# Expert results packed by counts, stored from GpSimd's queue; four direct experts instead of six; no weight loads for idle spares

**Profile.** One profiled execution on the slowest core, in us unless ns is written; L12 is line 12 of the kernel. 1 busy time (PEld: TensorE's weight loads), 2 busy tenths in 40 slices (PEclk: granted clock), 3 DMA queues, 4 the chain that ended last, 5 costly groups with the idle time before them and its releaser, 6 DMA issues.

```text
span 2018.8 us, 35387 instructions; the slowest of 8 cores (1997.2 to 2018.8 us)
## 1 busy us (share of the span) xinstructions
PE 1685.4 (83%) x11754; PEld 948.5 (47%) x11754; DVE 957.9 (47%) x1776; ACT 814.3 (40%) x1350; POOL 439.6 (22%) x469
## 2 busy tenths in 40 slices
PE   5897857867989769588889999999894999998688
PEld 1343312334545436454346666666442555554643
DVE  3586845662433213266754454453355343322375
ACT  2331246432212112156657777776232222222163
POOL 0002023313211332444300100000002111231455
PEclk9898969987999879799889999999997999999799
DMA  8999999888999999838999999999017699999742
GB/s 163 175 112 112 138 129 128 198 178 213 259 266 272 222 237 268 266 125 112 114 118 113 129 119 116 115 113 127 7 42 239 210 311 308 293 323 271 245 150 110
DMA packets 90435, 360.66 MB, mean 179 GB/s; under 512 B 13523, under 2 KB 14163, under 8 KB 67968
## 3 DMA queue, kind: packets, MB, share of 16 engines
q0 software_dynamic: 45120, 190.25, 59.2%
q1 hardware_dynamic: 44544, 166.88, 25.6%
q10 hardware_dynamic: 576, 1.05, 0.2%
HBM read 421.66 MB, written 160.96 MB: 289 GB/s over the span
## 4 chain that ended last, share of the span: by engine, by line
PE 65%; DMA 10%; DVE 8%; issue 7%; ACT 7%; POOL 1%; SPq 1%; DVEq 0%; ACTq 0%; another core or an unknown queue 0%; POOLq 0%
PE ps L1104 15%; PE ps L1117 7%; PE ps L2172 5%; DMA ysd<-ysb 5%; PE ps L593 4%; PE ps L1935 4%; PE ps L1892 3%; PE ps L610 3%; PE ps L2291 3%; PE ps L2238 2%; PE ps L2268 2%; PE ps L2196 2%; PE ps L1084 2%; DMA h<-xT 2%; PE ps L2243 2%
## 5 line engine op out<-in xcount | busy, mean ns | idle before, releaser
L1104 PE MATMUL ps<-xTT,ring 128*128 128x384 bf16 (+1 forms) x2304 | 374.0, 325 | 42.0 <-DMA ring<-w_moe,ov 14.7
L1104 PEld LDWEIGHTS ps<-xTT,ring 128*128 128x128 bf16 x2304 | 222.9, 102 | 192.3 <-issue 63.0
L2342 ACT ACTIVATE pt<-ps,cst_s 128x512 bf16<-128x512 f32 (+1 forms) x352 | 196.1, 587 | 82.3 <-PE ps L2243 48.7
L1576 DVE TENSOR_TENSOR hdn<-ps,sgs 128x384 bf16<-128x384 f32 (+1 forms) x144 | 75.1, 527 | 270.9 <-PE ps L1104 218.7
L1117 PE MATMUL ps<-ring,hdn 128*128 128x512 bf16 x800 | 179.7, 381 | 4.2 <-DVE hdn L1576 4.2
L1216 ACT ACTIVATE sgs<-ps 128x384 f32<-128x384 f32 (+1 forms) x144 | 66.4, 468 | 234.4 <-PE ps L1104 185.6
L523 POOL DMA_DIRECT2D w<-w_moe x78 | 40.5, 521 | 508.2 <-PE ps L2243 205.7
L1935 PE MATMUL ps<-xgC,wpg 128*128 128x512 bf16 x512 | 125.4, 389 | 15.8 <-DVE xgC L2012 14.0
L1587 DVE COPY ysb<-ps 128x512 f32<-128x512 f32 x100 | 69.2, 692 | 143.1 <-DMA ysd<-ysb 56.3
L1226 ACT COPY ysb<-ps 128x512 f32<-128x512 f32 x100 | 58.6, 586 | 193.9 <-PE ps L1117 107.4
L593 PE MATMUL ps<-xgA,w 128*128 128x512 bf16 x512 | 122.7, 395 | 8.9 <-DVE xgA L502 6.5
(11 more groups left out here) (272 smaller groups left out, 2707.7 us busy)
## 6 DMA issues: line engine op xcount, KB each, us to landing
w<-w_moe POOLq DMA_DIRECT2D x78, 1024.0 KB, 31.9
ring<-w SPq DMA_DIRECT2D x78, 1024.0 KB
ysd<-ysb SPq DMA_DIRECT2D x90, 512.0 KB
ring<-w_moe POOLq DMA_DIRECT2D x18, 1024.0 KB, 27.6
ysd<-zt SPq DMA_DIRECT2D x4, 2048.0 KB, 127.4
xr<-xrow SPq DMA_DIRECT2D x32, 256.0 KB, 2.8
yT<-h SPq DMA_DIRECT2D x32, 256.0 KB
h<-xT SPq DMA_DIRECT2D x28, 256.0 KB, 13.8
```

Source lines behind the costliest of these rows:

```text
L1104: mm = T.matmul(PS[b][:, 0:n], lhsT=wsl(l, e, j, k, hc * 128, 128), rhs=xTT[:, m % 2, k, 0:n], start=k == 0, stop=k == NC8 - 1)
L1576: V.tensor_tensor(out=hdn[:, mi % 2, hc, 0:n], in0=PS[psr.slot('gu', l, e, hc, 1)][:, 0:n], in1=sgs[:, sgsr.slot(l, e, hc), 0:n], op=ALU.m ...
L2342: ex = A.activation(out=pt_[:, s, a:z], in_=PS[psr.slot('s', hh, i)][:, a:z], func=AF.Exp, bias=cst[:, CO['ab'] + hh * 17 + d:CO['ab'] + h ...
```

**Timings so far.**

| | before |
|---|---|
| time, median of 3 runs | 2026.78 us (2009.30 to 2099.74) |
| profiled execution, its own time | 2019.82 us |
| its span, slowest of 8 cores (core 3) | 2018.8 us (the cores: 1997.2 to 2018.8) |
| PE busy (matmul) | 1685.4 us, 83% |
| DVE, ACT, POOL busy | 957.9, 814.3, 439.6 us |
| queue q0 (GpSimd's): output, share of 16 DMA engines | 190.25 MB, 59.2% |
| queue q1 (SyncE's): output, share of 16 DMA engines | 166.88 MB, 25.6% |
| DMA issues | w16 casts x78 of 1 MB; w16 loads x78 of 1 MB; direct weights x18 of 1 MB; ysd zeroes x5, 9.5 MB |

**Computes.**

```python
def moba_attention(xn, w_qkv, q_gain, k_gain, w_o): ...   # block-sparse attention, 8 heads of 128
def conformer_conv(xn, ...): ...                          # pointwise, causal depthwise conv of 31, pointwise

def hier_moe(xn, w_group, b_group, w_router, b_router, w_gate, w_up, w_down):
    B, S, D = xn.shape
    xf = xn.reshape(-1, D)                                               # (T,D)
    g_prob = jax.nn.softmax((xf @ w_group + b_group).astype(jnp.float32), axis=-1)   # (T,G)
    g_w, g_idx = lax.top_k(g_prob, 1)                                    # (T,1)
    e_logits = jnp.einsum('td,gde->tge', xf, w_router) + b_router      # (T,G,E)
    e_logits = jnp.take_along_axis(e_logits, g_idx[:, :, None], axis=1)[:, 0].astype(jnp.float32)  # (T,E)
    e_prob = jax.nn.softmax(e_logits, axis=-1)
    e_w, e_idx = lax.top_k(e_prob, EXPERT_TOPK)                          # (T,2)
    e_w = e_w / jnp.sum(e_w, axis=-1, keepdims=True)
    weights = g_w * e_w                                                  # (T,2)
    expert_id = g_idx * EXPERTS_PER_GROUP + e_idx                        # (T,2)
    combine = jnp.sum(jax.nn.one_hot(expert_id, N_EXPERTS, dtype=jnp.float32) * weights[..., None],
                      axis=1).astype(xn.dtype)                           # (T,NE), 2 nonzeros per row
    y = jnp.zeros_like(xf)
    for e in range(N_EXPERTS):
        hdn = jax.nn.silu(xf @ w_gate[e]) * (xf @ w_up[e])
        y = y + combine[:, e:e + 1] * (hdn @ w_down[e])
    return y.reshape(B, S, D)

def reference(x, p, ...):          # x (8, 2048, 1024) float32, two layers, 16 experts with hidden 512
    h = x
    for i in range(DEPTH):
        xn = rms_norm(h, g_mix[i])
        mix = conformer_conv(xn, ...) if i % 2 == 0 else moba_attention(xn, ...)
        h = h + mix
        h = h + hier_moe(rms_norm(h, g_ffn[i]), moe_w_group[i], moe_b_group[i], moe_w_router[i],
                         moe_b_router[i], moe_w_gate[i], moe_w_up[i], moe_w_down[i])
        ple_gate = jax.nn.sigmoid(rms_norm(h, g_ple[i]) @ ple_w_gate[i])
        h = h + ple_gate * (p[i] @ ple_w_proj[i])
    return h
```

**Modification.** The results in `ysd` are packed: expert e begins at the sum of the counts of the experts ahead of it (`off`), the tensor has 4096 rows, and each result tile is stored by an indirect DMA of GpSimd with the row numbers `yrow`; rows beyond an expert's count get a number out of bounds and are skipped. Nothing is zeroed. SyncE's queue keeps only the weight loads, one after another as ring slots come free. Four experts of layer 0 are direct instead of six, so two more are cast in stage A, and the order `seq` is another. A spare pass that no expert needs gets row numbers out of bounds for its weights too, so that they are skipped. In GpSimd's program the stores of an expert stand ahead of the direct weights that are issued in the same step, the direct part of a spare's weights comes one step later, and the stores of the last expert stand ahead of the loads of `wpg`, `wpp` and `ptb`. The last expert's stores are no longer in two halves.

```diff
--- before.py
+++ after.py
@@ -23,7 +23,7 @@
 XROWS = CAP + 128
 NBR = 3
 NSP = 2
-NROW = 16 * XROWS + 128 * (NSP + 1)
+NROW = 2 * S_LEN
 NOV = 10
 NIN = 4096
 NH = 8
@@ -40,8 +40,8 @@
 NPT = 4
 NGB = 6
 NPX = 3
-ND = 6
-NZY = -(-(NROW - NE * CAP) // 512)
+ND = 4
+SKIP = float(2 * NROW)
...
@@ -773,7 +771,7 @@
 
         tiles_of = [CAP // 128] * NE + [1] * NSP
         NEX = NE + NSP
-        seq = [0, 1, 2, 6, 7, 3, 8, 9, 4, 10, 11, 5, NE, NE - 4, NE + 1, NE - 3, NE - 2, NE - 1]
+        seq = [0, 1, 2, 4, 5, 3, 6, 7, 8, 9, 10, 11, NE, NE - 4, NE + 1, NE - 3, NE - 2, NE - 1]
 
         def direct(l, e):
             return l == 0 and e < ND
@@ -802,19 +800,7 @@
                 Y.wait_ge(*(dv_row if tt < 2 and i % 2 == 0 else act_row).at(l, i))
                 Y.dma_start(out=xr[i * 128:(i + 1) * 128, :], in_=xrow[l][:, i % 4, :]).then_inc(*d_xr[i % 4].up(l, i))
 
-        def sp_zero(n):
-            j = NE * CAP // 128 + n * 4
-            k = min(4, NROW // 128 - j)
-            if n == 0:
-                Y.wait_ge(*dv_init.at('zt'))
-            Y.wait_ge(*pe_conv.at(2 + n, 0))
-            Y.dma_start(out=ysd[j * 128:(j + k) * 128, :].rearrange("(p a) (q d) -> p (a q) d", p=128, d=512),
-                        in_=zt[:].unsqueeze(1).to_broadcast([128, 2 * k, 512])).then_inc(*d_zy.up(n))
-
         def sp_B(l):
-            if l == 0:
-                for n in range(NZY):
-                    sp_zero(n)
             sp_rows(l, 0)
             sp_rows(l, 1)
             sp_rows(l, 2)
@@ -828,22 +814,12 @@
             for i in range(12, 16):
                 Y.wait_ge(*d_xr[i % 4].at(l, i))
             sp_load_w(l, 2)
-            for n, e in enumerate(seq):
-                for a in range(tiles_of[e]) if e < NE else ():
-                    i = ysr.slot(l, e, a)
-                    halves = 2 if e == NE - 1 else 1
-                    Y.wait_ge(*dv_ys.at(l, e, a))
-                    for q in range(halves):
-                        if q == halves - 1:
-                            Y.wait_ge(*act_ys.at(l, e, a))
-                        w = D // halves
-                        Y.dma_start(out=ysd[e * CAP + a * 128:e * CAP + (a + 1) * 128, q * w:(q + 1) * w],
-                                    in_=ysb[:, i, q * w:(q + 1) * w]).then_inc(*d_y[i].up(*((l, e, a, 'half') if q < halves - 1 else y_key(l, e, a))))
-                    ysr.done((l, e, a), d_y[i])
-                if n + NBR < NEX:
-                    sp_load_w(l, n + NBR)
+            for n in range(NBR, NEX):
+                sp_load_w(l, n)
 
         last_row = G.to_reg(S_LEN - 1)
+        last_y = G.to_reg(NROW - 1)
+        last_all = G.to_reg(NE * 768 - 1)
         last_own, last_w16 = G.to_reg(ND * 768 - 1), G.to_reg((NE - ND) * 768 - 1)
...
                 else:
                     G.indirect_dma_start(ring[:, i, j * 2048:(j + 1) * 2048], None, w16_rows[l],
-                                         bass.IndirectOffsetOnAxis(ov0[:, 2 + j, e - NE:e - NE + 1], 0)
-                                         ).then_inc(*d_wov[e - NE].up(l, j))
+                                         bass.IndirectOffsetOnAxis(ov0[:, 2 + j, e - NE:e - NE + 1], 0),
+                                         bounds_check=last_all, oob_is_err=False).then_inc(*d_wov[e - NE].up(l, j))
+        def pool_spare_own(l, e):
+            i = ringr.slot(l, e)
             if l == 0:
                 G.wait_ge(*d_wov[e - NE].at(l, 5, 'copy'))
                 for j in range(6):
@@ -900,14 +878,24 @@
                                          bounds_check=last_own, oob_is_err=False).then_inc(*d_wov[e - NE].up(l, j))
 
         def pool_spare_y(l, e):
-            if e == NE and l == 0:
-                G.wait_ge(*d_zy.at(NZY - 1))
             i = ysr.slot(l, e, 0)
             G.wait_ge(*dv_ys.at(l, e, 0))
             G.wait_ge(*act_ys.at(l, e, 0))
             G.indirect_dma_start(ysd, bass.IndirectOffsetOnAxis(ov0[:, 1, e - NE:e - NE + 1], 0), ysb[:, i, :],
-                                 None).then_inc(*d_yo[e - NE].up(l))
+                                 None, bounds_check=last_y, oob_is_err=False).then_inc(*d_yo[e - NE].up(l))
             ysr.done((l, e, 0), d_yo[e - NE])
+
+        def pool_store_y(l, e):
+            if e >= NE:
+                pool_spare_y(l, e)
+                return
+            for a in range(tiles_of[e]):
+                i = ysr.slot(l, e, a)
+                G.wait_ge(*dv_ys.at(l, e, a))
+                G.wait_ge(*act_ys.at(l, e, a))
+                G.indirect_dma_start(ysd, bass.IndirectOffsetOnAxis(yrow[:, a, e:e + 1], 0), ysb[:, i, :],
+                                     None, bounds_check=last_y, oob_is_err=False).then_inc(*d_y[i].up(*y_key(l, e, a)))
+                ysr.done((l, e, a), d_y[i])
 
         def pool_B(l):
             if l == 1:
@@ -936,12 +924,15 @@
             for n in range(NEX):
                 if n + 2 < NEX:
                     pool_load_x(l, n + 2)
-                    if n and direct(l, seq[n + 2]):
-                        pool_own_w(l, seq[n + 2])
-                    if seq[n + 2] >= NE:
-                        pool_spare_w(l, seq[n + 2])
-                if n and seq[n - 1] >= NE:
-                    pool_spare_y(l, seq[n - 1])
+                if n:
+                    pool_store_y(l, seq[n - 1])
+                if n and n + 2 < NEX and direct(l, seq[n + 2]):
+                    pool_own_w(l, seq[n + 2])
+                if n + 2 < NEX and seq[n + 2] >= NE:
+                    pool_spare_w(l, seq[n + 2])
+                if n + 1 < NEX and seq[n + 1] >= NE:
+                    pool_spare_own(l, seq[n + 1])
+            pool_store_y(l, seq[NEX - 1])
             G.wait_ge(*pe_dn.at(l, seq[NEX - 3], tiles_of[seq[NEX - 3]] - 1, 1))
             for c in range(NC8):
                 G.dma_start(out=wpg[:, c, :], in_=w_pg[l].rearrange("(c p) n -> p c n", p=128)[:, c, :]).then_inc(*d_wc.up())
@@ -1181,8 +1172,6 @@
...
-            if l == 0:
-                A.wait_ge(*d_zy.at(NZY - 1))
...
+            V.tensor_tensor_scan(out=inc[:], data0=ones16[:], data1=n16[:], initial=0.0, op0=ALU.mult,
+                                 op1=ALU.add).then_inc(*r.up())
+            V.wait_ge(*r.now())
+            V.tensor_tensor(out=off[:], in0=inc[:], in1=n16[:], op=ALU.subtract).then_inc(*r.up())
+            V.tensor_tensor(out=unused[:], in0=rowid[:].unsqueeze(2).to_broadcast([128, 4, 16]),
+                            in1=n16[:].unsqueeze(1).to_broadcast([128, 4, 16]), op=ALU.is_ge).then_inc(*r.up())
+            V.wait_ge(*r.now())
+            V.scalar_tensor_tensor(out=unused[:], in0=unused[:], scalar=SKIP, in1=rowid[:].unsqueeze(2).to_broadcast([128, 4, 16]),
+                                   op0=ALU.mult, op1=ALU.add).then_inc(*r.up())
+            V.wait_ge(*r.now())
+            V.tensor_tensor(out=unused[:], in0=unused[:], in1=off[:].unsqueeze(1).to_broadcast([128, 4, 16]),
+                            op=ALU.add).then_inc(*r.up())
+            V.wait_ge(*r.now())
+            V.tensor_copy(out=yrow[:], in_=unused[:]).then_inc(*r.up(l, 'yrow'))
 
 
         def dv_ids(l):
             r = dv_rt
+            t3 = tmp[:].rearrange("p t g e -> p t (g e)")
             for k in range(2):
-                V.tensor_tensor(out=Xe[:, k], in0=A12[:, k], in1=eid.unsqueeze(1).to_broadcast([128, 16, 16]),
+                V.tensor_tensor(out=t3, in0=A12[:, k], in1=off[:].unsqueeze(1).to_broadcast([128, 16, 16]),
                                 op=ALU.mult).then_inc(*r.up())
-            V.wait_ge(*r.now())
-            for k in range(2):
-                V.tensor_reduce(out=se2[:, k], in_=Xe[:, k], axis=AX.X, op=ALU.add).then_inc(*r.up())
-            V.tensor_scalar(out=ok2[:], in0=sf[:], scalar1=float(CAP), scalar2=None, op0=ALU.is_gt).then_inc(*r.up())
-            V.wait_ge(*r.now())
-            V.tensor_scalar(out=ov2[:], in0=se2[:], scalar1=float(128 - CAP), scalar2=float((NE - 1) * CAP), op0=ALU.mult,
-                            op1=ALU.add).then_inc(*r.up())
-            V.wait_ge(*r.now())
-            V.tensor_tensor(out=ov2[:], in0=ov2[:], in1=ok2[:], op=ALU.mult).then_inc(*r.up())
-            V.wait_ge(*r.now())
-            V.tensor_scalar(out=ok2[:], in0=sf[:], scalar1=float(XROWS), scalar2=None, op0=ALU.is_le).then_inc(*r.up())
-            V.wait_ge(*r.now())
+                V.wait_ge(*r.now())
+                V.tensor_reduce(out=se2[:, k], in_=t3, axis=AX.X, op=ALU.add).then_inc(*r.up())
+                V.wait_ge(*r.now())
 
         def dv_slots(l):
             r = dv_rt
-            V.scalar_tensor_tensor(out=sf[:], in0=se2[:], scalar=float(CAP), in1=sf[:], op0=ALU.mult, op1=ALU.add).then_inc(*r.up())
-            V.wait_ge(*r.now())
-            V.tensor_scalar(out=sf[:], in0=sf[:], scalar1=dump1[:], scalar2=None, op0=ALU.subtract).then_inc(*r.up())
-            V.wait_ge(*r.now())
-            V.tensor_tensor(out=sf[:], in0=sf[:], in1=ov2[:], op=ALU.add).then_inc(*r.up())
```

(45 more changed lines are left out.)

**Effect.** The kernel now needs 1.2% more time.

The changed kernel took 2044.62 us (median of 4 runs, 2041.16 to 2047.13) against 2023.92 us of the kernel before; the ratio is 1.0125, with a 95% interval of 1.0066 to 1.0185. It is slower, by about 1.2%. The forecast was 2010 us, with a range of 1978 to 2042 us. Some executions run longer, at a lower granted clock on the cores of one die (the kernel before has one, of 2099.74 us), and all ratios leave them out, so a ratio is not always that of the medians beside it.

What follows compares the result with a forecast made beforehand. The prediction took the layer-0 expert stage to be bound by DMA, with some 50 us to give. Its sum was 2027 - 42 + 3 + 30 = 2018 us, lowered to 2010 us as likeliest; range 1978 to 2042 us.

Steps and rivals of the forecast that it cites:

- Two more experts are cast ahead of the first expert stage: Before the first expert stage: six more 1 MB casts add about 49 us of queue, 9.5 MB of zeros leave it; +3 us.
- The embedding loads now stand behind the last y store and ahead of the combine gathers: GpSimd's queue before each combine: 3.5 MB take 27 us, about 10 hidden; 14 to 17 us later per layer, +30 us.
- The layer-0 expert stage was to give back 42 us: Layer-0 expert stage, DMA-bound: fewer direct experts, spare weights and y bytes, and loads no longer behind y stores, regain about 42 us.
- Layer 1 was to gain nothing: Layer-1 expert stage, 294 us with TensorE busy 287 us: it hardly stalls, so it gains nothing.
- The way to slower that was named: Gathers 24 us late in both layers, first stage late by 10 us, only 25 us regained: 2060 us.

**Why the prediction was wrong.**

The changed kernel is slower because two delays outweigh what the expert stage gained. Two more experts are cast ahead of the first expert stage, which starts 23.5 us later; and the loads of the embedding matrices now stand in GpSimd's queue just ahead of the combine gathers, so the combine stages start 15.3 and 13.3 us later behind their expert stages. That is 52 us, against 24 us that the layer-0 expert stage gained. With both undone, that is with six direct experts and with the embedding loads ahead of the last y stores, four executions took 1996.70 to 2013.24 us, 0.987 of the kernel before (0.9785 to 0.9956); with both in place the kernel took 2044.62 us, 1.0125 of it. Each alone took some 20 us off the mean span of the 8 cores, which was 2026.2 us: 2005.8 us with the loads put back, 2006.9 us with six direct experts. On the slowest core, which sets the time, six direct experts alone gave almost nothing (2045.7 us, 1.0071 of the kernel before); why its cores spread more was not isolated.

**Two more experts are cast ahead of the first expert stage: forecast +3 us, measured +23.5 us. This step failed.** The forecast set 49 us of added casts against 9.5 MB of zeros that go away, and took them to be nearly even; the 46 us that it so credited to the zeros had no working behind them. They are not even, for two reasons.

First, the zeros had cost the casts little. With the same 30 casts the last one landed at 384 us with the zeros and at 369 us without them; with 36 casts it landed at 427 us and with 39 at 463 us (means of the cores). So the missing zeros bought some 15 us of the casts' queue, while six more casts took some 58 us and three more another 36 us.

Second, what matters is whether the casts still run when the rows of the tokens are stored to xr, from about 387 us on. These stores are 256 KB each on another queue, but they share the 16 DMA engines with the casts, and with the direct weights of the first two experts that stand behind the casts in their queue. The packets of the row stores have 2 KB and those of the casts 8 KB, and the DMA records of core 3 after the change show them taking turns: from 400 to 410 us 117 packets of casts and 119 of row stores began, from 410 to 420 us 122 and 118; and 209 of the 239 cast packets began within 12 ns of the end of a packet of a row store, where about 60 would by chance. A cast packet took 1.2 us there, so the 8 packets of a row store that each engine gets wait for about 8 cast packets, some 10 us, and four stores in flight (there are four row tiles) some 38 us. That is the size of the waits in the chain after the change, 26.6, 33.0 and 23.5 us on core 1 and one of 43.9 us on core 3. From issue to landing the row stores of core 3 had a median of 8.1 us before, 23.2 us after, 4.0 us with 30 casts and no zeros and 29.1 us with 39 casts. The Trainium skill, in "DMA: Bandwidth & Descriptors", section "Queues, rings and completion order", says that each DMA engine goes round the queues that have work, a packet at a time; the records of this case agree, with the counts just given, and the unit of a turn is one record of the trace.

As the row stores begin at about 387 us, casts that end before cost nothing: with 30 casts the first expert started at 467.5 us, about as before (465.8 us), although the casts ended some 15 us earlier. Casts behind that point cost more and more of their time: with 36 casts, which ran 40 us beyond it, the start was 489.3 us, 22 us later, and with 39, which ran another 36 us, it was 522.4 us, 33 us later again. Two more executions with 36 casts had it at 494 us, so these steps are known to some 5 us. A sum of bytes over the whole stage could not show this; the share of the DMA engines in the stretch from 380 us on, and the landing times of the row stores, could have.

**The embedding loads now stand behind the last y store and ahead of the combine gathers: forecast +14 to +17 us in each layer, +30 us in all; measured +15.3 and +13.3 us. This step held.** Before, the loads were issued 34 us ahead of the stage's end; now the last store and then the loads come first, and the gathers do not overtake them. With the loads put back ahead of the last stores, and nothing else changed, the gaps between the expert stages and the combine stages went from 31.6 and 32.0 us to 14.8 and 16.3 us. On core 3 the first gather then took 5.7 us to land and not 17.2 us.

**The layer-0 expert stage was to give back 42 us: measured 24.1 us. The mechanism was right in part, and this term too large.** The engines were indeed relieved (DMA share 0.97 to 0.73). But the forecast took the share of 0.97 for the reason of all 50 us by which the stage was longer than that of layer 1, and the layer-1 stage ran with a share of 0.95 in the same kernel. The largest single gain that was isolated is the skip of weights for idle spares: with these loads put back the stage was 17 us longer in layer 0 and 8 us in layer 1. In the traces TensorE waited 12 to 38 us a core for weights of spares before, 24.8 us on the mean core, and after 11 to 14 us on four cores and not at all on the others, 6.4 us on the mean core. By these waits that is 18 of the 24 us, and all other parts together gave some 6 us. One thing that held them down is the order in a queue, of which the forecast had named a part without a price. The y stores are now in GpSimd's queue, and those of the pass two places ahead of the direct expert 3 were issued 13 to 16 us after its 3 MB of weights and stood behind them. Here is the timeline of GpSimd on core 1 after the change (start us, us, ...):

```profile
548.25 1.71 POOL L850 DMA_DIRECT2D ring<-w_moe  x3
...
564.22 0.98 POOL L896 DMA_INDIRECT ysd<-ysb,r_yrow  x1 [0.27 <-issue]
...
590.17 1.02 POOL L896 DMA_INDIRECT ysd<-ysb,r_yrow  x1 [11.89 <-DVE ysb L1567]
```

The store issued at 564.2 us landed 31.6 us later, and the next store of the ring of three had to wait for it. With three direct experts, all loaded before the first y store, the stage was 300.8 us long and not 314.8 us, and TensorE's waits for the copies into `ysb` went from 3.7 to 8.6 us a core to at most 1.3 us. So the fourth direct expert costs about 14 us; that all of it is this stall is not shown, as the stage then also starts later and loads one expert less in float32. Placing the stores ahead of the direct weights in the program, as the change does, protects only the stores of the step in which they are issued; those of the next expert are behind. But a direct expert in the middle does not always cost this: with six direct experts, three of them in the middle, the stage was 320.0 us, only 5 us more than with four. Why the second and third cost so little was not isolated; the order of the passes was another, too.

**Layer 1 was to gain nothing: measured 3.2 us less. The size nearly held, the reason did not.** The mean hides two groups. On cores 4 to 7 the stage went from 295.0 to 284.6 us, and waits of 7 to 9 us for weights of a spare went away; on cores 0 to 3 it went from 292.3 to 296.4 us, for a reason that was not isolated. With the loads for idle spares put back the mean was 8 us longer. So there was something to gain, and part of it was given back.

**The sum.** The terms were -42 + 3 + 30, which gives 2018 us; the forecast went 8 us below that after one profiled execution of the kernel before, not for a cause in the change. The measured terms are -24 + 24 + 29, with -3 in the layer-1 expert stage and -7 in the other stretches, which the change hardly touches: +18 on the mean core. So the two wrong terms, the casts by 20 us and the expert stage by 18 us, both fell on the same side. The way to slower that was named, a first stage late by 10 us, gathers 24 us late in both layers and only 25 us regained, had the right places; the late start was underrated in it (23.5 us) and the lateness of the gathers overrated (13 to 15 us a layer).

A rival for the late start was the new arithmetic for the packed rows, which stands ahead of the first expert on VectorE. It falls: with all of it in place and six direct experts, the start was 467.5 us, within 2 us of the kernel before. A rival for the gap was that indirect stores land late. It falls too, since the gap closed with them in place.

**What to carry to other kernels.**

- A transfer that nobody waits for still has a deadline on both sides. Before adding to a backlog, find what the next stage issues first, and whether the backlog is over by then; up to that point added transfers may be free (30 casts), and behind it they cost a growing part of their time (22 us for the first 40 us beyond it, 33 us for the next 36).
- When stores are moved into a queue, follow the whole program order of that queue: what comes after the moved instruction has moved too. Here an unchanged block of loads went from 34 us before the stage's end to just ahead of the gathers, for 29 us over two layers.
- A saving in a stage whose total load falls from 0.97 to 0.73 of the engines may still be cut short by one queue's order; read the longest waits for that queue, not the share (one store of 31.6 us here). The layer-1 stage before the change ran with a share of 0.95 and had hardly a stall.

**What the runs showed of the hardware that I had not expected.**

- Two queues that both have work took turns packet for packet (117 and 119 began in 10 us), so the queue with the slow packets sets the pace of both: the median 256 KB row store took 22 to 29 us where casts ran beside it, and 3 to 4 us where they had ended and no direct weights followed at once. In the kernel before, where direct weights followed the casts at once, it took 8 to 13 us.
- 9.5 MB of plain stores of 2 KB packets in the same stretch delayed the casts by only some 15 us, although they were issued on another queue of the same engines and moved at one packet of theirs for one of the casts (273 and 245 began in 20 us on core 3). A packet of 2 KB took 0.09 us, one of a cast 1.2 us.
